# Routed experts taken in the order of their token counts, in groups of two and of three

**Profile.** One profiled execution on the slowest core, in us unless ns is written; L12 is line 12 of the kernel. 1 busy time (PEld: TensorE's weight loads), 2 busy tenths in 40 slices (PEclk: granted clock), 3 DMA queues, 4 the chain that ended last, 5 costly groups with the idle time before them and its releaser, 6 DMA issues.

```text
span 1684.7 us, 23420 instructions
## 1 busy us (share of the span) xinstructions
PE 1621.7 (96%) x8880; PEld 888.6 (53%) x8880; DVE 656.6 (39%) x1278; ACT 439.8 (26%) x913; POOL 12.9 (1%) x26
## 2 busy tenths in 40 slices
PE   6999999999999999999979999999999999999995
PEld 3467776544444444444434877674444445444442
DVE  1675534432223232322387644362323232322325
ACT  1013322222222222222210234032222222222222
POOL 0000000000000000000000000000000000000000
PEclk9999999999999999999989999999999999999998
DMA  9999215599999999999759952258999999999980
GB/s 379 400 403 376 100 52 223 238 378 384 383 379 391 374 395 374 391 377 377 293 215 402 391 200 100 100 208 319 390 379 388 376 395 377 383 383 377 394 339 25
DMA packets 102046, 539.50 MB, mean 320 GB/s; under 512 B 8545, under 2 KB 8561, under 8 KB 51825
## 3 DMA queue, kind: packets, MB, share of 16 engines
q1 hardware_dynamic: 99760, 529.55, 78.7%
q0 software_dynamic: 2240, 9.35, 1.5%
HBM read 537.80 MB, written 1.06 MB: 320 GB/s over the span
## 4 chain that ended last, share of the span: by engine, by line
PE 91%; DVE 3%; SPq 3%; ACT 1%; DMA 1%; issue 1%; PEldq 0%; DVEq 0%; ACTq 0%
PE ps L517 89%; SPq L422 3%; DVE parts L1130 1%; PE ps L907 1%; DMA ring<-in_w_ada 1%; ACT wide L958 1%; PE ps L732 0%; PE ps L909 0%; PE ps L577 0%; DVE wide L1307 0%; PE ps L934 0%; DVE bst L1315 0%; PE ps L694 0%; DVE wide L1332 0%; DVE wide L1313 0%
## 5 line engine op out<-in xcount | busy, mean ns | idle before, releaser
L517 PE MATMUL ps<-ring,mid 128*64 128x512 f32 (+1 forms) x2208 | 521.1, 593 | 3.0 <-DVE mid L1299 2.6
L517 PEld LDWEIGHTS ps<-ring,mid 128*64 128x64 f32 (+1 forms) x2208 | 175.9, 141 | 324.3 <-issue 318.3
L517 PE MATMUL ps<-ring,small 128*64 128x512 f32 (+1 forms) x1280 | 250.1, 561 | 2.8 <-DMA ring<-in_w_ada 2.7
L517 PEld LDWEIGHTS ps<-mid,wide 128*128 128x128 bf16 x1632 | 181.8, 145 | 65.3 <-issue 52.5
L517 PE MATMUL ps<-uT,ring 128*128 128x256 f32 (+1 forms) x1024 | 207.7, 360 | 3.4 <-ACT wide L958 3.3
L517 PE MATMUL ps<-mid,wide 128*128 128x256 bf16 x1632 | 203.2, 275 | 0.0
L517 PE MATMUL ps<-wide,small 128*128 128x512 bf16 x792 | 192.7, 379 | 3.1 <-ACT wide L958 2.7
L517 PEld LDWEIGHTS ps<-uT,ring 128*128 128x128 f32 x1024 | 174.9, 193 | 31.7 <-issue 7.5
L958 ACT ACTIVATE small<-ps 128x256 f32<-128x256 f32 (+2 forms) x172 | 69.5, 404 | 393.3 <-PE ps L517 379.8
L958 ACT ACTIVATE wide<-ps,wslot 128x512 bf16<-128x512 f32 x128 | 87.9, 687 | 279.3 <-PE ps L517 279.3
L1466 DVE SCALAR_TENSOR_TENSOR wide<-ps,wslot,wide 128x512 f32<-128x512 f32 x128 | 96.1, 751 | 165.9 <-ACT wide L958 165.9
(11 more groups left out here) (146 smaller groups left out, 828.1 us busy)
## 6 DMA issues: line engine op xcount, KB each, us to landing
ring<-in_w_exp_gate SPq DMA_DIRECT2D x128, 1024.0 KB, 8.0
ring<-in_w_exp_up SPq DMA_DIRECT2D x128, 1024.0 KB, 9.8
ring<-in_w_exp_down SPq DMA_DIRECT2D x128, 1024.0 KB, 7.3
ring<-in_w_ada SPq DMA_DIRECT2D x56, 1024.0 KB, 15.1
ring<-in_w_in SPq DMA_DIRECT2D x40, 1024.0 KB, 11.5
ring<-in_w_o SPq DMA_DIRECT2D x8, 1024.0 KB, 6.9
ring<-in_w_br_fox SPq DMA_DIRECT2D x4, 1024.0 KB, 14.5
ring<-in_w_br_dil SPq DMA_DIRECT2D x4, 1024.0 KB, 17.1
```

What stands on the lines that cost most here:

```text
L517: return nc.tensor.matmul(dst, lhsT, rhs, start=start, stop=stop, **kw)
```

**Starting point.**

- median of 3 runs: 1688.08 us (1686.96 to 1690.26)
- profiled execution, time and span: 1686.49 us, span 1684.7 us
- PE busy: 1621.7 us, 96% of the span
- PEld / DVE / ACT busy: 888.6 / 656.6 / 439.8 us
- DMA: 539.50 MB, mean 320 GB/s
- chain that ended last: PE 91%, DVE 3%, SP queue 3%
- expert weights: 3 x 128 transfers of 1024 KB

**Task.**

```python
def moe(h, w_router, router_bias, w_eg, w_eu, w_ed, w_sg, w_su, w_sd):
    ...
    _, eidx = lax.top_k(jnp.where(emask > 0, sel, NEG_INF), TOP_K)
    gw = jnp.take_along_axis(scores, eidx, axis=-1)
    gw = gw / jnp.sum(gw, axis=-1, keepdims=True) * ROUTED_SCALE
    routed = routed_experts(h, eidx, gw.astype(h.dtype), w_eg, w_eu, w_ed)
    return routed + swiglu(h, w_sg, w_su, w_sd)

def swiglu(h, w_gate, w_up, w_down):
    return (jax.nn.silu(h @ w_gate) * (h @ w_up)) @ w_down
```

**Patch.** Each layer starts with two pairs, experts 0 to 3, as before. The other 60 are sorted on chip by how many tokens they have: the count of each is compared with all others, which gives a permutation matrix (`place`); ranks and weights of the tokens are brought into that order by a transpose and a matmul with it, and the order itself is read by SyncE, which loads expert weights by that index. The pass over the 60 alternates pairs of 64 and 64 rows with triples of 64, 32 and 32 rows: 12 pairs and 12 triples, 36 places of 64 rows and 24 of 32 for the experts with the fewest tokens. A further pass is run if more than 36 experts have over 32 tokens left, or if one has over 64. The loop that was 8 rounds of 4 pairs is one body of 24 groups. The groups' slots in the ring are laid out ahead by `pieces`. Two memsets on GpSimd go, and nothing is scattered in the first group.

```diff
+PAIR, TRIPLE = (64, 64), (64, 32, 32)
+FIRST = (PAIR, PAIR)
+PASS = (PAIR, TRIPLE) * 12
+NF, NP = len(FIRST), len(PASS)
+N_FIRST = sum(len(g) for g in FIRST)
+JOBS = sum(len(g) for g in PASS)
+N_BIG = sum(w == CAP for g in PASS for w in g)
+N_SMALL = JOBS - N_BIG
+assert N_FIRST + JOBS == NE and N_BIG * CAP + N_SMALL * CAP // 2 == NP * P
...
+def job(i):
+    return sum(len(g) for g in PASS[:i])
+def ranks(again):
+    big = list(range(N_BIG)) if not again else list(range(N_BIG - N_FIRST)) + list(range(JOBS, NE))
+    small = list(range(N_BIG, JOBS))
+    assert (N_BIG - N_FIRST + 1) * (CAP + 1) > S * TOPK and (N_BIG + 1) * CAP > S * TOPK
+    row = []
+    for g in PASS:
+        for w in g:
+            row.append((big if w == CAP else small).pop(0))
+    return row
+def pieces(groups):
+    out, at = [], 0
+    for g in groups:
+        gu, down, order = {}, {}, []
+        left = [("gu", e) for e in range(len(g))] + [("down", e) for e in range(len(g))]
+        while left:
+            k = 0
+            if left[0][0] == "gu" and at % SLOTS == SLOTS - 1:
+                k = [w for w, _ in left].index("down")
+            what, e = left.pop(k)
+            (gu if what == "gu" else down)[e] = (at % SLOTS, at // SLOTS)
+            order.append((what, e))
+            at += 2 if what == "gu" else 1
+        out.append((gu, down, order))
+    assert at % SLOTS == 0
+    return out, at // SLOTS
+FIRST_PIECES, FIRST_TURNS = pieces(FIRST)
+PASS_PIECES, PASS_TURNS = pieces(PASS)
...
-                def pair(q, rnd, o):
-                    for slot, e, w in zip(gu_slots(q), (0, 0, 1, 1), (ex_g, ex_u, ex_g, ex_u)):
-                        load(slot, expert_gen(slot, q, l, rnd), w[l, o, 2 * q + e], KT)
-                    for e, slot in enumerate(down_slots(q)):
-                        load(slot, expert_gen(slot, q, l, rnd), ex_d[l, o, 2 * q + e], 2)
+                        load(slot, static_gen(slot, n, l, base), w[:, tiles, col:col + width], count // 2)
+                def group(of, gen, passes, experts):
+                    gu, down, order = of
+                    for what, e in order:
+                        if what == "gu":
+                            slot, turn = gu[e]
+                            for i, w in enumerate((ex_g, ex_u)):
+                                load(slot + i, gen(slot + i, turn, l, passes), w[l, experts[e]], KT)
+                        else:
+                            slot, turn = down[e]
+                            load(slot, gen(slot, turn, l, passes), ex_d[l, experts[e]], 2)
...
+                for i in range(NF):
+                    group(FIRST_PIECES[i], first_gen, base, [2 * i, 2 * i + 1])
                 sp.wait_ge(pass_ready, l + 2)
                 apart(sp)
                 end = sp.value_load(passi[0:1, 0:1], min_val=1, max_val=4 * DEPTH)
-                with sp.Fori(base * ROUNDS + 1, end * ROUNDS) as rnd:
-                    for q in range(OCT // 2):
-                        pair(q, rnd, rnd % ROUNDS)
+                with sp.Fori(base, end) as p:
+                    sp.wait_ge(order_ready, p + l + 1)
+                    apart(sp)
+                    for i in range(NP):
+                        group(PASS_PIECES[i], pass_gen, p,
+                              [sp.value_load(order_now[0:1, job(i) + e:job(i) + e + 1], min_val=0, max_val=NE - 1)
+                               for e in range(len(PASS[i]))])
...
+                pe.wait_ge(rankw_ready, l + 1)
+                for i, src in enumerate((erank, wtok)):
+                    for tt in range(TT):
+                        m = nc.tensor.transpose(YB[0][0:NE, (2 * i + tt) * P:(2 * i + tt) * P + P], src[:, tt, :], ident)
+                m.then_inc(expt_ready, 1)
...
+                def group(number, i, b, widths, of, gen, passes, double, weights, first):
+                    gu, down, order = of
+                    cols = bounds(widths)
+                    for e in range(len(widths)):
+                        slot, turn = gu[e]
+                        both_landed(slot, [gen(slot + k, turn, l, passes) for k in range(2)])
+                    if not first:
+                        pe.wait_ge(sts_ready, number)
+                    for t in range(KT):
+                        if i % 2 == 0 and t % 2 == 0:
+                            pe.wait_ge((xg_act, xg_dve)[t // 2 % 2], double * 2 + t // 4 + 1)
+                        for e, (a, z) in enumerate(cols):
+                            m = mm(HB[a:z, :], xg[b][:, t, i % 2 * P + a:i % 2 * P + z],
+                                   gu_view(gu[e][0])[:, :, t, :], t == 0, t == KT - 1, tile_position=(0, a))
+                            if freed and t < KT - 1:
+                                free(m)
+                    m.then_inc(gu_ready, 1)
+                    for e in range(len(widths)):
+                        freed.extend((gu[e][0], gu[e][0] + 1))
+                    if first:
+                        pe.wait_ge(sorted_used, l + 1)
+                    gather(double + 1, 1 - b, i % 2 * 2)
+                    if not first:
+                        scatter(number, i + 1, 0)
+                    pe.wait_ge(h_ready, number + 1)
+                    for ft in range(2):
+                        nc.tensor.transpose(HB[:, ft * P:ft * P + P], hb[:, ft:FF:2], ident)
+                    own = slice((2 * b + i % 2) * P, (2 * b + i % 2) * P + P)
+                    for tt in range(TT):
+                        nc.tensor.transpose(HB16[:, tt * P:tt * P + P], sel[:, tt, own], identb[:, :])
+                    for k in range(3):
+                        for tt in range(TT):
+                            m = mm(HB[:, FF + P:FF + P + len(widths)], sel[:, tt, own], weights(k, tt),
+                                   k == 0 and tt == 0, k == 2 and tt == TT - 1)
+                    m.then_inc(ht_ready, 1)
+                    if not first:
+                        scatter(number, i + 1, 1)
+                    gather(double + 1, 1 - b, i % 2 * 2 + 1)
+                    for e in range(len(widths)):
+                        slot, turn = down[e]
+                        pe.wait_ge(ring_full[slot], (gen(slot, turn, l, passes) + 1) * 16)
+                    pe.wait_ge(hts_ready, number + 1)
+                    for half in range(2):
+                        for ft in range(2):
+                            for e, (a, z) in enumerate(cols):
+                                m = mm(YB[half][a:z, :], hT[:, ft * P + a:ft * P + z],
+                                       down_view(down[e][0])[:, ft, half * 512:half * 512 + 512], ft == 0, ft == 1,
+                                       tile_position=(0, a))
+                                if half and ft and e < len(widths) - 1:
+                                    m.then_inc(ring_free[down[e][0]], 1)
+                        m.then_inc(yb_ready, 1)
+                    freed.append(down[len(widths) - 1][0])
...
+                pe.wait_ge(place_ready, l + 1)
+                pe.wait_ge(xg_dve, double * 2 + 1)
+                for k in range(2 * TT):
+                    mm(GB[:, k * P:k * P + P], expT[:, k * P:k * P + P], place)
+                pe.wait_ge(xg_act, double * 2 + 2)
+                apart(pe)
+                mm(YB[0][0:1, 0:2 * NE], cst[0:NE, C_COL:C_COL + 1], place).then_inc(sorted_ready, 1)
+                for i in range(NF):
+                    group(NF * l + base * NP + i, i, 0, FIRST[i], FIRST_PIECES[i], first_gen, base, double,
+                          lambda k, tt: wp_first[:, k, tt, 2 * i:2 * i + 2], i == 0)
+                last_freed(NF * (l + 1) + base * NP)
+                with pe.Fori(base, end) as p:
+                    for i in range(NP):
+                        group(NF * (l + 1) + p * NP + i, i, 1 - i // 2 % 2, PASS[i], PASS_PIECES[i], pass_gen, p,
+                              2 * l + 1 + p * (NP // 2) + i // 2,
+                              lambda k, tt: wp[:, k, tt, job(i):job(i) + len(PASS[i])], False)
+                    last_freed(NF * (l + 1) + p * NP + NP)
...
+                V.tensor_tensor(left, ps[7][:, 2 * NE:3 * NE], cst[:, C_TAKEN:C_TAKEN + NE], ALU.subtract)
+                dve.wait_ge(rankw_ready, l + 1)
...
+                step(V.scalar_tensor_tensor(leftx, left, 1.0, ident[:, 0:NE], ALU.mult, ALU.mult, accum_out=leftc[:, :]))
+                V.scalar_tensor_tensor(leftx, left, leftc[:, :], ones[:, 0:NE], ALU.is_gt, ALU.mult, accum_out=before[:, 0:1])
+                step(V.scalar_tensor_tensor(wmore[:, 0, 0:NE], left, leftc[:, :], tri_strict[:, 0:NE], ALU.is_equal, ALU.mult,
+                                            accum_out=before[:, 1:2]))
+                V.tensor_scalar(place, cst[0:NE, C_PLACE:C_PLACE + 2 * NE], before[0:NE, 0:1], before[0:NE, 1:2],
+                                ALU.subtract, ALU.is_equal).then_inc(place_ready, 1)
+                V.scalar_tensor_tensor(leftx, left, float(CAP // 2), ones[:, 0:NE], ALU.is_gt, ALU.mult, accum_out=many[:, 0:1])
```

(207 more changed lines are left out.)

133 lines of the change are left out of this document (38 added, 95 removed).

**Effect.** Slower: a run takes 9.6% more time than it did.

The kernel after takes 1851.06 us (1849.18 to 1854.76, 4 runs) against 1689.17 us before (1686.96 to 1690.43, 4 runs): ratio 1.0963, 95% interval 1.094 to 1.0985. It is 9.6% slower. Each expert's weights are still loaded once a layer (128 transfers of each matrix), so no second pass ran.

A forecast was written before the change was run, and what follows sets the result against it. The prediction took TensorE to bound the expert stages before and DMA after. Expert stages -88 us (44 a layer), sort +10 and the second layer's head +7 gave -71 us: 1617 us, range 1588 to 1645.

The forecast's parts named there:

- The kernel before is bound by TensorE in the expert stages: Expert stages before: TensorE sets the time, 16.30 us a pair, 522 us a layer for 32 pairs.
- A triple costs little more than a pair, since narrow matmuls were seen side by side: Gate/up and down of a triple: little above a pair's time, so TensorE needs some 426 us for 26 groups.
- The rival, narrow matmuls two at a time, 5.3 us more for a triple: Triples in the expert stages: 12 cost 64 us more a layer, about 1635 us in all; no chance of its own given.
- DMA then sets the end, at 394 to 420 GB/s: Expert stages after: loading 60 sorted experts takes 464 us (450 to 480), the stage 478 against 522.
- The sort costs 5 us a layer: Start of each layer: short VectorE operations, four transposes and five small matmuls add an estimated 5 us.
- The second layer's head pays 7 us for the emptier ring: Second layer's head: the ring of loaded weights is some 3 MB short there, costing 7 us.
- A second pass would be the strongest way to a slower time: Sorted experts: over 36 with more than 32 tokens adds some 460 us, about 2080 us; unlikely, slower overall 0.05.

**Why the prediction was wrong.**

The main cause of the outcome: in a triple, matmuls of 64 columns and of 32 columns alternate, and TensorE runs the two widths one after the other. A triple took 29.62 us where a pair took 16.30. With the wide expert of each triple cut into two tiles of 32 columns, and nothing else changed, a triple took 16.43 us and the kernel 1624.5 us instead of 1851.1; with the mixture put into the old kernel and nothing else (the second expert of each pair as two tiles of 32 columns, beside the first one's 64), that kernel went from 1687.9 to 2541.6 us.

The sum of the loss, in the two profiled executions (1854.76 and 1686.49 us): the last group of the second layer ends 168.2 us later, at 1830.73 for 1662.48 us. (The stage before thus reaches to 1662 us, not to about 1640.) 24 triples at 13.3 us more than a pair are +320 us; 52 groups instead of 64, at 16.3 us, are -196. TensorE waits for weights six times, 22 us. Behind each of these waits the granted clock was 0.50 (1.2 GHz) for 3 to 6 us, and the gate/up there took 17.5 to 18.9 us for 15.90, together 14 us more. Another 6.5 us come from the stretch ahead of the first expert stage, at a granted clock of 0.84 (280 to 300 us) where it was 1.00 with no triples in the kernel; its cause is not shown. That makes 166. The sort, the missing scatters and the transposes that are gone at the ends of rounds cancel: with the sort, the loads by index and the long body kept, but pairs only, the kernel took 1688.4 us for 1687.9.

Point by point:

- *The kernel before is bound by TensorE in the expert stages.* Right: it is busy for all 100 of 100 us, and when the mixture of widths in the old kernel made each of its 64 pairs 13.4 us longer on TensorE, 856 us in sum, the kernel took 854 us more.
- *A triple costs little more than a pair, since narrow matmuls were seen side by side.* **This step failed.** The evidence was 16 records, all of them 32 columns wide, at 66 ns each. (The prediction compared them with 203 ns for a record with all 128 columns, which is a mean over two shapes; the 768 records with 128 columns against 256 take 175.6 us, 229 ns each. That four ran side by side still follows.) It showed that four equal tiles overlap, which is true: four of 32 columns took 7.07 us for a gate/up, just what two of 64 take. It said nothing of unequal ones, and the sum used no row in which two widths take turns. Measured for the mixture: 15.90 us for gate/up, 8.01 for down. With all 64 columns first, gate/up took 14.02 us, which is 16 turns and one change of width: (14.02 - 0.13) / 16 = 0.87 us a turn. In the triple the 64 columns take such a turn alone and the two of 32 another together, 8 times, and 15 changes of width at 0.134 us come on top: 13.9 + 2.0 = 15.9.
- *The rival, narrow matmuls two at a time, 5.3 us more for a triple.* It had the sign of the risk and not its size: 13.3 us. By TensorE's time alone the break-even lies at 196 / 24 = 8.2 us a triple: 5.3 is below it, 13.3 above.
- *DMA then sets the end, at 394 to 420 GB/s.* Not reached after the change (DMA fell to 318 to 350 GB/s), but right as a mechanism once the wide expert was cut into two tiles of 32 columns: DMA at 398 to 417 GB/s in windows at a share of 0.97 to 1.01, and 1624.5 us where 1617 was forecast for that course. That the two lie so near is in part luck: the expert stage of the first layer then took 491 us, where 478 was the estimate, and other terms made up for it.
- *The sort costs 5 us a layer.* Its price was about right, 4.6 us later at the start of the stage in the kernel with the sort and pairs only. That it stays in the time was not: a first group without scatter (1.7 us) and six transposes fewer at the ends of rounds (2.5 us) gave nearly all of it back.
- *The second layer's head pays 7 us for the emptier ring.* Hardly: from the first projection of the second layer to its first gate/up it took 287.2 us with the wide expert cut in two (832.21 to 1119.42), 282.5 before (854.82 to 1137.33) and 286.4 with the sort and pairs only (854.86 to 1141.23). That leaves 0.8 us for the ring.
- *A second pass would be the strongest way to a slower time.* It didn't occur. The loss came by a way that the sum held to be settled.

The Trainium skill, in "TensorEngine Tiling (Array Packing)", section "Key Properties", states that different tiles can load and multiply in parallel, and that "Changing tiling mode (not just tile) drains the TensorE". The runs agree with it, if going from tiles of 64 columns to tiles of 32 is such a change of mode: parallel among equal widths, and 0.134 us for a change of width beyond the lost overlap.

**What to carry to other kernels.**

When matmuls of part of the array's columns are to run side by side, give them all one width, even if a wide one has to be cut in two with the same moving data: 64 records of 32 columns took 7.07 us where 48 records of 64 and 32 took 15.90. Where the widths must differ, put all of one width first; that took 2.4 us off each triple, 58 us for 24 of them (one run, 1780.1 us for 1851.1). Both are shown here for fp32 weights and tiles of 64 and 32 columns, the wide one in the first half of the array; other widths and places were not run. And a rate read from a trace holds for the pattern in which it was measured: before a sum rests on a new mixture of shapes, look whether any row has that mixture.

**What the runs showed of the hardware.**

A short wait of TensorE for weights costs more than its length. In the kernel after, the gate/up of a triple that starts after such a wait:

```profile
850.90 18.64 PE L604 MATMUL ps<-ring,mid 128*64 128x512 f32 x48 [4.02 <-DMA ring<-in_w_exp_up]
```

It takes 18.64 us instead of 15.90, 2.7 us more after 4.0 us of idleness. The window around another wait, of 4.32 us at 469 us, shows the granted clock at 0.89 over 30 us:

```profile
460.00:490.00 30.00, 25.68 (x94) 7.06 (x93) 4.14 (x6) 3.71 (x7) 0.00 (x0) 0.89 0.77 312
```

0.89 is a part of the time at 1.2 GHz and the rest at 2.4. With the wide expert cut into two tiles of 32 columns, where DMA sets the pace, the same happens more often:

```profile
609.27 9.63 PE L604 MATMUL ps<-ring,mid 128*32 128x512 f32 x64 [5.50 <-DMA ring<-in_w_exp_up]
...
646.38 7.07 PE L604 MATMUL ps<-ring,mid 128*32 128x512 f32 x64 [0.56 <-DMA ring<-in_w_exp_up]
```

After 5.50 us of waiting the gate/up took 9.63 us, after 0.56 us it took 7.07. TensorE waited 87.3 us for up weights in that kernel. Which of its 1624.5 us the lower clock cost, and which the loads alone would take, no run here separates. Nor is the order of loading tested: in the kernel after, TensorE waits for up weights at the start of a triple (at 469, 660 and 851 us in the first layer), and what in the ring's order makes them late was left open.
